# Rescheduling the vector work around the first up-projection of a two-layer decoder step

### What does this kernel compute?

```python
for i in range(2):                          # two layers, 1024 prompt tokens + 8 sample tokens
    h = mixer(x)                            # attention, then @ w_o
    x = layer_norm(ALPHA * x + h, ln_g[i, 0], ln_b[i, 0])
    gu = x @ w_up[i]                        # 1024 -> 2 * 2816
    g, u = gu[..., :2816], gu[..., 2816:]
    gc = conv_b + sum(conv_w[j] * gfull[:, j:j + T] for j in range(3))   # causal, over tokens
    f = (silu(gc) * u) @ w_down[i]          # 2816 -> 1024
    x = layer_norm(ALPHA * x + f, ln_g[i, 1], ln_b[i, 1])
```

### What does the change do?

Norms of chunk three start two items later, and their means are placed one item otherwise; the gate of chunk one comes one item later; both halves of a weight block of a "c" unit are split by one instruction on each engine; the low parts of the normed rows of chunks two and three move from VectorE to GpSimd; the four differences of token chunks and their low parts are spread one to an item, and start later; and on ScalarE the split of a down-projection weight comes ahead of that of the hidden rows.

```diff
+def whole(n, operand):
+    return UNITS[n][0] == "c" and operand in (A11, A21)
 def operand_plan():
...
-            free = last[place(n, operand)] + 1
+            if UNITS[n][0] == "c" and operand in (A12, A22):
+                last[place(n, operand)] = end
+                continue
+            free = max(last[place(n, operand) + k] for k in range(2 if whole(n, operand) else 1)) + 1
...
 def norm_block(stage, what, at):
-        return stage_end(0) + 2 + at + (1 if what in ("mean", "var") else 0)
+        return stage_end(0) + 2 + at + (1 if what == "var" else 0)
     if stage == 1 and what == "mean":
-        return stage_end(1) + 2
+        return stage_end(1) + 3
...
-        return (O_ITEMS, O_ITEMS + 7)[stage - 1] + at + late
+        return (O_ITEMS, O_ITEMS + 9)[stage - 1] + at + late
...
-TURNED_X = norm_block(NCH - 1, "low", 12)
+TURNED_X = norm_block(NCH - 1, "low", 12) + 1
+TURN_LOW_AT = {T2: 3, T3: 4, T1: 5, T4: 6}
...
-                    todo.append((AT["g", n, m, 0] + 3.5, lambda m=m: store_first(m)))
+                    todo.append((AT["g", n, m, 0] + 4.5, lambda m=m: store_first(m)))
...
# ScalarE: the order inside an item
-                for c1, kt in HIDDEN_AT.get(b, ()):
-                    hidden_high(c1, kt)
                 for e in DOWN_AT.get(b, ()):
                     if DOWN[0] + e < n_items:
                         split_down(e)
+                for c1, kt in HIDDEN_AT.get(b, ()):
+                    hidden_high(c1, kt)
...
-                for k in (1, 2):
-                    if b == TURNED_X + k:
-                        turned_high(TURN_ORDER[2 * k - 2])
-                        turned_high(TURN_ORDER[2 * k - 1])
+                for i, at in TURN_LOW_AT.items():
+                    if b == TURNED_X + at - 1:
+                        turned_high(i)
...
# GpSimd
+                if what == "low" and stage in (1, 2):
+                    off = PARTS[stage][0]
+                    pool.wait_ge(s_y, KT * stage + 2 * k + 2)
+                    pool.tensor_tensor(two(x_lo[:, :, off:off + n], k, n), two(z[zp], k, n),
+                                       f32(two(x_hi[:, :, off:off + n], k, n)), ALU.subtract).then_inc(s_ln, 1)
...
# VectorE
             def split_operand(n, operand):
                 dve.wait_ge(s_whi, lows((n, operand)))
-                src = sum_at[operand] if operand in sum_at else raw_of(n, operand)
-                dve.tensor_tensor(operand_lo(n, operand), src, f32(operand_hi(n, operand)), ALU.subtract).then_inc(s_wlo, 1)
+                size = 2 if whole(n, operand) else 1
+                src = sum_at[operand] if operand in sum_at else raw_of(n, operand, size)
+                dve.tensor_tensor(operand_lo(n, operand, size), src, f32(operand_hi(n, operand, size)), ALU.subtract).then_inc(s_wlo, 1)
...
-                if what == "low" and not stored(stage):
+                if what == "low" and not stored(stage) and stage not in (1, 2):
                     low_x(stage, k)
...
-                if done(b - 1, "u"):
-                    gate(b, done(b - 1, "u")[1])
+                if done(b - 2, "u"):
+                    gate(b - 1, done(b - 2, "u")[1])
...
-                for k in (0, 1):
-                    if b == TURNED_X + k:
-                        turn_x(TURN_ORDER[2 * k])
-                        turn_x(TURN_ORDER[2 * k + 1])
-                for k in range(4):
-                    if b == TURNED_X + 2 + k // 2:
-                        turned_low(TURN_ORDER[k])
+                if 0 <= b - TURNED_X < 4:
+                    turn_x(TURN_ORDER[b - TURNED_X])
+                for i, at in TURN_LOW_AT.items():
+                    if b == TURNED_X + at:
+                        turned_low(i)
```

More of the change, by code:

```diff
@@ L1433, in trunk, with operand_hi, operand_lo @@
         flat_o = [x[:, :, :].rearrange("p m c -> p (m c)") for x in o_first]
-        def operand_hi(n, operand):
+        def operand_hi(n, operand, size=1):
             i = place(n, operand)
-            return w_hi[:, i // 2, HB * (i % 2):HB * (i % 2 + 1)] if i < 6 else flat_o[0][:, HB * (i - 6):HB * (i - 5)]
-        def operand_lo(n, operand):
+            return w_hi[:, i // 2, HB * (i % 2):HB * (i % 2 + size)] if i < 6 else flat_o[0][:, HB * (i - 6):HB * (i - 5)]
+        def operand_lo(n, operand, size=1):
             i = place(n, operand)
-            return w_lo[:, i // 2, HB * (i % 2):HB * (i % 2 + 1)] if i < 6 else flat_o[1][:, HB * (i - 6):HB * (i - 5)]
+            return w_lo[:, i // 2, HB * (i % 2):HB * (i % 2 + size)] if i < 6 else flat_o[1][:, HB * (i - 6):HB * (i - 5)]
         over = [overlay[:, i * KT * CW:(i + 1) * KT * CW] for i in range(2)]
@@ L1446, in trunk, with raw_of @@
         raw_up = [raw[:, i] for i in range(RING)] + [over[1][:, 3 * HB:5 * HB]]
-        def raw_of(n, operand):
+        def raw_of(n, operand, size=1):
             block = raw_up[(2 * n + (1 if operand in (A21, A22) else 0)) % 4]
-            return block[:, HB:2 * HB] if operand in (A12, A22) else block[:, 0:HB]
+            return block[:, HB:2 * HB] if operand in (A12, A22) else block[:, 0:HB * size]
         def hidden(x, kt, n):
@@ L1755, in split_operand @@
                     act.wait_ge(w_in[(2 * n + j) % 4], arrived[n, j])
-                    src = raw_of(n, operand)
-                act.copy(operand_hi(n, operand), src).then_inc(s_whi, 1)
+                    src = raw_of(n, operand, size)
+                act.copy(operand_hi(n, operand, size), src).then_inc(s_whi, 1)
             def split_down(e):
@@ L2070, in turned_low @@
             def turned_low(i):
-                dve.wait_ge(s_thi, TURN_ORDER.index(i) + 1)
+                dve.wait_ge(s_thi, list(TURN_LOW_AT).index(i) + 1)
                 hi, lo = (turned(x, i).rearrange("p (k c) -> p k c", k=KT // 2) for x in range(2))
@@ L2383, in first_up @@
                     operand = operands[kt // 4]
-                    if kt % 4 == 0:
+                    if kt % 4 == 0 and (n, operand) in LOW:
                         pe.wait_ge(s_wlo, lows((n, operand)))
@@ L2397, in pair_product @@
                 if r == 0 and what < B11:
-                    pe.wait_ge(s_tlo, TURN_ORDER.index(what) + 1)
+                    pe.wait_ge(s_tlo, list(TURN_LOW_AT).index(what) + 1)
                 if r == 0 and i == 0:
```

### What did one profiled run look like?

One profiled execution on the slowest core, in us unless ns is written; L12 is line 12 of the kernel. 1 busy time (PEld: TensorE's weight loads), 2 busy tenths in 40 slices (PEclk: granted clock), 3 DMA queues, 4 the chain that ended last, 5 costly groups with the idle time before them and its releaser, 6 DMA issues. The chain is left out here.

```text
span 3066.9 us, 55192 instructions
## 1 busy us (share of the span) xinstructions
PE 2971.0 (97%) x20587; PEld 2851.4 (93%) x20587; DVE 1937.1 (63%) x4128; ACT 1514.2 (49%) x3355; POOL 800.7 (26%) x813
## 2 busy tenths in 40 slices
PE   8999999999999989989999999999899899999998
PEld 7999999999999969989999999989799899999997
DVE  3234343343434367888888767679778788887666
ACT  4555554555554543563444444457746544344453
POOL 4444443444344413310000012244332100000112
PEclk9999999999999999999999999999999999999999
DMA  6766776678577464432222565411144322225563
GB/s 227 291 240 231 268 275 240 242 265 292 192 253 273 161 214 167 143 128 81 95 83 93 170 189 181 140 51 52 56 160 132 125 90 95 85 93 170 189 209 115
DMA packets 143849, 518.00 MB, mean 169 GB/s; under 512 B 25392, under 2 KB 69824, under 8 KB 140752
## 3 DMA queue, kind: packets, MB, share of 16 engines
q1 hardware_dynamic: 143072, 513.70, 48.7%
q0 software_dynamic: 224, 0.26, 0.1%
q10 hardware_dynamic: 288, 0.52, 0.0%
HBM read 452.94 MB, written 238.66 MB: 226 GB/s over the span
## 5 line engine op out<-in xcount | busy, mean ns | idle before, releaser
L102 PE MATMUL a_gemm<-x_hi,a_w_hi 128*128 128x352 f32 (+1 forms) x1728 | 560.7, 325 | 11.7 <-DVE x_lo L718 11.7
L103 PE MATMUL a_gemm<-x_lo,a_w_hi 128*128 128x352 f32 (+1 forms) x1728 | 553.6, 320 | 0.0
L104 PE MATMUL a_gemm<-x_hi,a_w_lo 128*128 128x352 f32 (+1 forms) x1728 | 551.4, 319 | 0.0
L102 PE MATMUL bank<-t_t_hi,w_hi 128*128 128x340 f32 (+1 forms) x1376 | 441.4, 321 | 6.7 <-DVE w_lo L2031 6.7
L103 PE MATMUL bank<-t_t_lo,w_hi 128*128 128x340 f32 (+1 forms) x1376 | 438.1, 318 | 0.0
L104 PE MATMUL bank<-t_t_hi,w_lo 128*128 128x340 f32 (+1 forms) x1376 | 437.5, 318 | 0.0
L102 PE MATMUL bank<-x_hi,w_hi 128*128 128x352 f32 (+1 forms) x1152 | 377.9, 328 | 28.9 <-DVE w_lo L2024 26.6
L103 PE MATMUL bank<-x_lo,w_hi 128*128 128x352 f32 (+1 forms) x1152 | 372.7, 324 | 0.0
L104 PE MATMUL bank<-x_hi,w_lo 128*128 128x352 f32 (+1 forms) x1152 | 371.8, 323 | 0.0
L102 PEld LDWEIGHTS a_gemm<-x_hi,a_w_hi 128*128 128x128 f32 x1728 | 325.7, 188 | 13.9 <-issue 9.7
L810 DVE CUSTOM_DVE_ANT_0 a_sp<-a_scores,a_mask 128x128 f32<-128x128 f32 (+1 forms) x384 | 112.1, 348 | 354.7 <-PE a_scores L993 354.6
(11 more groups left out here) (341 smaller groups left out, 6571.6 us busy)
## 6 DMA issues: line engine op xcount, KB each, us to landing
roll<-cache SPq DMA_DIRECT2D x128, 1023.5 KB
raw<-w_down_k SPq DMA_DIRECT2D x110, 512.0 KB, 4.3
raw<-w_up SPq DMA_DIRECT2D x106, 512.0 KB, 3.6
raw<-w_a SPq DMA_DIRECT2D x72, 512.0 KB, 3.8
roll<-cache SPq DMA_DIRECT2D x16, 2044.0 KB
raw<-w_o SPq DMA_DIRECT2D x48, 512.0 KB, 3.5
t_overlay<-w_up SPq DMA_DIRECT2D x34, 512.0 KB, 4.5
h_scr<-rows SPq DMA_DIRECT2D x44, 340.0 KB, 4.6
```

What stands on the lines that cost most here:

```text
L102: pe.matmul(out, w_hi, x_hi, start=first, stop=False)
L103: pe.matmul(out, w_hi, x_lo, start=False, stop=False)
L104: return pe.matmul(out, w_lo, x_hi, start=False, stop=last)
```

### How long did it take before?

| | |
|---|---|
| time, median of three runs | 3066.54 us |
| the profiled execution's own time | 3068.83 us |
| its span | 3066.9 us |
| TensorE matmul busy | 2971.0 us (97%) |
| VectorE busy | 1937.1 us (63%) |
| ScalarE busy | 1514.2 us (49%) |
| GpSimd busy | 800.7 us (26%) |

### What happened to the run time?

Change in run time: +1.0%.

The changed kernel takes 3101.05 us, the median of four runs (3098.25 to 3104.64), against 3069.56 us for the kernel before in the same session. The ratio is 1.0103 with a 95% interval of 1.0081 to 1.0125: the change makes the kernel 1% slower.

What follows compares the result with a forecast made beforehand. TensorE was taken to bound the kernel (busy 97% of the span), held up by VectorE in the c units. 18 us saved less 4 us lost gave 14 us saved: 3052 us, range 3040 to 3064 us.

Steps and rivals of the forecast that it cites:

- 24 us of work and blocking: VectorE in each layer's c units: gate blocking, low parts and whole splits together free about 24 us, against 13 us of TensorE's waits.
- the 18 us: TensorE's waits for low parts of weights in the c units: 18 of the 26.6 us taken as saved.
- the gate an item later: VectorE in the first layer's c units: should end most of its 11.1 us of blocking on ScalarE's SiLU.
- GpSimd's low parts: Eight low parts of normed rows go from VectorE to GpSimd, taking 6.8 us per layer off VectorE.
- the rival in the prediction: VectorE stalls or slows during GpSimd's 1619 ns subtractions, late token sums stall first f units: 3078 us; slower by over 0.3%: 0.07.
- The means: TensorE's 5.1 us of waits for the norms' means: chunk one's an item earlier, chunk two's later, taken as even.
- The token differences: First f unit of each layer: differences end later and ScalarE waits for all four low parts, 2 us lost per layer.

### Why was the prediction wrong?

**The forecast** was 14 us faster, 3052 us; the kernel became 1% slower, 3101 us. The sum was: 18 us saved of the 26.6 us that TensorE waits for low parts of up-projection weights in the first thirteen units (the "c" units, chunk one alone), because VectorE gets rid of 24 us of work and blocking per layer; 4 us lost at the first unit that needs the token differences.

**The main cause of the outcome is the store.** When the gate (the product of chunk one's SiLU rows and its up rows) moved an item on, the store of its result moved with it, from 3.5 to 4.5 items after the gate item, and so behind the next loads of weights on the one queue that issues both. In four cases read in the first layer it was issued 1.5 to 3.7 us after its gate, because a load ahead of it waits for VectorE, and in the median it landed 3.9 us after its issue instead of 2.0. ScalarE, which may not overwrite that buffer before, stood 60.4 us for it (before: no such wait), with the weight casts behind it. With that one constant put back, and all else as changed, the kernel took 3072.7 us, 0.9999 of the time before: the store's place cost as much as the whole net loss.

**The step that failed** is the 18 us, and in it the sentence that the gate an item later should end most of VectorE's 11.1 us of blocking: it was counted as a saving without a price. The blocking did end; the gate no longer waits for the SiLU in that stretch. But only VectorE's side was counted. The two buffers of the gated rows are written by ScalarE, finished by VectorE and emptied by the transfer queue; an item later for the gate is an item less for the store, and the store's later place, which stands in the diff, had no term. Where the sum left 8.6 us of waits for low parts, 33.3 us were measured. The saving itself is real: in a version with the store, the last "c" unit's gate, ScalarE's order and GpSimd's low parts put back, undoing the late gates costs about 0.45% (ratio 0.9952 against 0.9907), and VectorE's waits for the SiLU are back with them (10.1 us).

**The last gate before the first combined unit** (the first "f" unit) was overlooked too. That unit's up product writes the bank that this gate reads, and the late gate stood on VectorE behind other work of that unit, its convolution among it: TensorE waited 7.6 us for it in each layer, where it had not waited before. With this one gate put back that wait fell from 15.2 to 6.3 us in all and the time by about 0.3%.

**GpSimd's low parts** had the wrong sign. The forecast took 6.8 us per layer off VectorE; the rival in the prediction, that VectorE slows while GpSimd runs, was the right mechanism, though not the main cause. Moving only the low parts to GpSimd in the kernel before made it 0.17% slower (interval 0.06 to 0.27%). Taking them back, in the kernel with the store, the last gate and ScalarE's order put back, made it 11.7 us faster (3043.6 against 3055.3 us). The reason shows in the rows: the convolution took 823 ns with the low parts on GpSimd and 650 ns without, the whole-block splits 1389 and 1231 ns, and three groups of VectorE's instructions alone grew by 8.3 us in the first layer, more than the 6.8 us that it lost.

**ScalarE's order in the down projection** was in the diff, and the sum had no term for it. With the weight split ahead of the hidden rows ScalarE waited 60.9 us for weights' transfers (before: 13.4), and TensorE's waits there rose from 6.7 to 14.6 us. With the old order back they were 7.5 us, and the time was about 0.4% lower.

**The means** were taken as even; TensorE's waits for them fell from 5.1 to 0.7 us. **The token differences** were taken as a loss of 4 us, and the wider spacing of the norms got no term. The loss is there: ScalarE came to wait 13.6 us for their low parts in the changed kernel (before: no such wait), and in the kernel of 3043.6 us TensorE still waits 5.9 us for the last gate, and with the old places of norms and differences it doesn't. But undoing the new places all together costs 0.55% there, some 17 us. By its median this was the largest gain of the change, and in the changed kernel it was covered by the store.

**How near the 18 us were:** in the kernel of 3043.6 us TensorE waits 9.7 us for those low parts instead of 26.6, which is 16.9 us less. That this is close to the 18 us is in part luck, since GpSimd's share had to be taken out for it and the norms' spacing, which the sum left out, gave 9.7 us of it. The time fell by more than the waits: the same matmuls are busy for 2957.7 us instead of 2971.0, 13.3 us less, and the sum had no term for TensorE's clock.

**TensorE's clock** also took part of the price in the changed kernel: the 24 us of added waits came with 10.5 us more busy time for the same matmuls. These rows of the changed kernel are stretches around one wait for the gate: the stretch, its length in us, busy time of TensorE's matmuls and weight loads, VectorE, ScalarE and GpSimd, then the granted clock, the share of the DMA engines and GB/s.

```profile
1380.00:1384.00 4.00, 0.28 (x2) 0.00 (x0) 2.56 (x3) 4.00 (x7) 0.00 (x0) 1.00 0.01 2
1384.00:1388.00 4.00, 0.10 (x1) 0.10 (x1) 3.96 (x7) 3.89 (x8) 1.28 (x1) 0.60 0.00 0
1388.00:1390.00 2.00, 2.00 (x7) 2.00 (x8) 2.00 (x3) 1.17 (x1) 0.00 (x0) 0.50 0.60 123
1390.00:1392.00 2.00, 2.00 (x10) 2.00 (x9) 2.00 (x2) 0.00 (x0) 0.00 (x0) 0.60 0.88 299
1392.00:1394.00 2.00, 2.00 (x15) 2.00 (x14) 0.29 (x2) 0.00 (x0) 0.00 (x0) 1.00 0.51 205
```

TensorE is nearly idle in the first two rows, the clock falls during the second, and when work resumes at 1388 us it is at 0.50, the lower of its two levels (1.2 of 2.4 GHz): seven matmuls fall in 2 us where at 1.00 there are fifteen.

### What carries over to other kernels?

When a step on one engine is moved later, follow its buffer all the way round: who empties it, where that transfer stands in its queue, and who waits to fill it again; here a store placed behind a load inherited the load's wait and took 2 us more from issue to landing as well. Work moved to an idle engine is free only if the two engines don't slow one another, and this shows in the mean time of one instruction in the busy engine's rows (650 against 823 ns here), not in busy shares. A change of many parts that nets to a loss may hold several gains: here taking out the parts that lost, one by one, gave a kernel 0.9% faster than the one before (3043.6 us, ratio 0.9907), from a change that made it 1% slower.

### What did the runs show of the hardware that was not expected?

VectorE's instructions grew while GpSimd ran, and a single one can wait for most of a GpSimd instruction. In the changed kernel one GpSimd subtraction ran from 1346.06 us for 2.10 us, and the whole-block split that VectorE started at 1346.60 us took 2.64 us instead of 1.22: it ended 1.08 us after the subtraction, as if it had begun about when that ended. Instructions of VectorE that read one operand from a PSUM bank kept their time (851 and 512 ns, with GpSimd's subtractions or without). The Trainium skill, "SBUF — State Buffer", section "Who interferes with whom", says that a VectorE instruction with two SBUF inputs contends with a GpSimd instruction that reads SBUF, and that the ports which the two share are an exclusive lock. The rows here agree: the groups that grew (650 to 823, 1026 to 1218, 1231 to 1389 ns) have two inputs in SBUF.

A 176 KB store took 1.9 to 2.0 us from issue to landing when it was issued ahead of a 512 KB load on the same queue, and 3.9 us when it came about 0.4 us behind one. The Trainium skill, "DMA: Bandwidth & Descriptors", section "Queues, rings and completion order", says that each DMA engine takes the descriptors of a ring in order, which fits with these medians; no trace here shows the rings themselves.
